# Differential attention in a diffusion trunk: heads skewed by one more, side work in a bank of its own

### Which function is being tuned?

```
q, k, v = split(h @ diff_w_in)            # 8 heads, 2 maps of 64 channels; v has 128
q, k = axial_rope(q), axial_rope(k)       # latent tokens only
k = concat(cache_k, k); v = concat(cache_v, v)     # 256 cached + 512 latent keys
p = softmax(q . k * scale)                # per map c = 0, 1
w = p[0] - lam * p[1]
o = w @ v
o = rms_norm(o, diff_subln) * (1 - lam_init)       # over the 128 channels of a head
y = o @ diff_w_out
```

### Which lines change?

The heads are skewed by one more. Before the first head the jobs of *two* heads are run (six, alternating between two places in PSUM, `diff_slot`), and inside head h TensorE runs the jobs of head h+2. What stood at the head's start for the next head now lies inside the tiles of head h: rotation of q in tile 0 and of k in tile 1 (`rotate`), turning v in tiles 2 and 3 (`turn_v`), and in tile 4 the means for the norm of head h-1 (`means`). All of these go through one bank of PSUM, `lone`, handed on by the semaphore `side_used`; to free it, the two score arrays lie side by side over three banks (`sc_of`), and the scores of a tile are five matmuls where they were four. The first scores of head h+1 are issued in tile 4 of head h. `qr`, `kr`, the turned v and the head's output exist twice.

On VectorE the copy of a tile's output (`copy_o`) moves behind the weights of the next tile. The norm is spread: reciprocal of head h-1 in tile 4 of head h, product and gain in tile 0 of head h+1, remainder in tile 2. On ScalarE the squares and the rounding of the output go to tile 1, the rounding of weights behind the exponentials of tiles 0, 2 and 4, the stores of k and v to tile 0 and the loads of the cache to tile 4. Arithmetic, weights and transfers are the same.

```diff
-        dq, dk, dv_t, dv_tok = [df(n, U) for n in ("q", "k", "v_t", "v_tok")]
+        dq, dk, dv_t = [df(n, U) for n in ("q", "k", "v_t")]
+        qr, kr, dv_tok = [[df(f"{n}{j}", U) for j in range(2)] for n in ("qr", "kr", "v_tok")]
...
-        qr, kr = df("qr", U), df("kr", U)
...
-        o_sb = hf[0]
+        o_sb = hf
...
+        sc_of = [banks[:, 1024 + NK * c:1024 + NK * (c + 1)] for c in range(2)]
+        lone = banks[:, 1024 + 2 * NK:3072]
...
+        def diff_slot(i):
+
+            return 3 if i < 6 and i % 2 else 0
...
+                    def project(a, b, h_at=None):
...
+                            j, r, ps = n % SLOTS, TILE_OF_JOB[n] % RAW, result[diff_slot(i)]
...
+                                if i >= 2:
+                                    pe.wait_ge(job_used, n if i >= 6 else n - 1)
...
+                        if sides[0]:
+                            pe.wait_ge(side_used, sides[0])
+                        sides[0] += 1
...
+                    def rotate(h, src, part):
...
+                        pe.wait_ge(job_used, n0 + 3 * h + part + 1)
+                        side_free()
+                        nc.tensor.matmul(lone, turn[:], src[:, 0:N_SAMPLE], start=True, stop=True).then_inc(rot_done, 1)
...
+                    def turn_v(h, a, b):
...
+                            mm = nc.tensor.transpose(lone[:, (c - a) * P:(c - a + 1) * P], dv_t[:, c * P:(c + 1) * P], ident[:])
+                        mm.then_inc(vt_done, 1)
...
+                            nc.tensor.matmul(sc_of[0][:, 512:768], q[top, at], kcache[top, :], start=True, stop=True).then_inc(shared_done, 1)
...
+                            pe.wait_ge(shared_done, 4 * h + tile + 1)
+                            mm = nc.tensor.matmul(sc_of[1][:, 0:256], q[low, at], k[low, 0:256], start=True, stop=True)
...
+                    def first_scores(h):
...
+                        pe.wait_ge(qk_ready, h + 1)
+                        pe.wait_ge(cache_landed[h % 2], 32 * (h // 2 + 1))
+                        scores_of(h, 0)
...
+                    def means(hd):
...
+                        pe.wait_ge(osq_done, hd + 1)
+                        side_free()
+                        nc.tensor.matmul(lone, ones_d[:], sq[0][:, 0:N_SAMPLE], start=True, stop=True)
+                        nc.tensor.matmul(acc[3][:, 896:1024], ones_d[:], sq[0][:, N_SAMPLE:T], start=True, stop=True).then_inc(oms_done, 1)
+
+                    project(0, 3 * KT, KT * split_norms[2 * layer])
+                    rotate(0, dq, 0)
+                    project(3 * KT, 4 * KT)
+                    rotate(0, dk, 1)
+                    project(4 * KT, 5 * KT)
+                    turn_v(0, 0, 4)
+                    project(5 * KT, 5 * KT + 4)
+                    turn_v(0, 4, 5)
+                    project(5 * KT + 4, 6 * KT)
+                    first_scores(0)
...
-                    job_steps(n0, 0, 3 * KT, 1, KT * split_norms[2 * layer])
...
+                    for h in range(HEADS):
+                        kcache, vcache = kc[h % 2], vc[h % 2]
+                        for tile in range(5):
+                            last = (h, tile) == (HEADS - 1, 4)
+                            if not last:
+                                pe.wait_ge(exp_done, 2 * qt + 2)
...
-                        tokens(acc[2], dv_t, 5).then_inc(v_turned, 1)
-                        nc.tensor.matmul(acc[1][:, 0:512], turn[:], dq[:, 0:512], start=True, stop=True)
-                        nc.tensor.matmul(acc[1][:, 512:1024], turn[:], dk[:, 0:512], start=True, stop=True).then_inc(rot_done, 1)
...
-                            pe.wait_ge(o_copied, qt)
-                            head_norm(hd, acc[3])
...
-                        scores_of(0, kcache)
...
+                                scores_of(h, tile + 1)
+                            elif not last:
+                                first_scores(h + 1)
                             if qt:
                                 pe.wait_ge(o_copied, qt)
-                            if tile == 0 and h:
-                                pe.wait_ge(osqrt_done, hd)
+                            if tile == 4 and h:
+                                means(HEADS + h - 1)
+                            elif tile < 4 and h + 1 < HEADS:
+                                if tile < 2:
+                                    rotate(h + 1, (dq, dk)[tile], tile)
+                                else:
+                                    turn_v(h + 1, *((0, 4), (4, 5))[tile - 2])
+                            pe.wait_ge(w_ready, qt + 1)
...
-                            if h + 1 < HEADS:
-
-                                job_steps(n0 + 3 * (h + 1), 5 * tile, min(5 * tile + 5, 3 * KT), 1)
+                            if h + 2 < HEADS:
+
+                                s0 = 3 * KT * (h + 2)
+                                project(s0 + 5 * tile, s0 + min(5 * tile + 5, 3 * KT))
...
-                    for part in range(3):
-                        ahead(n0 + part)
+                    for i in range(6):
+                        ahead(n0 + i)
...
+                        act.wait_ge(o_copied, 5 * (h + 1))
+                        nc.scalar.activation(sq[0][:], o_sb[h % 2][:, 0:T], ACT.Square).then_inc(osq_done, 1)
...
+                        act.wait_ge(oms_done, hd + 1)
+                        nc.scalar.activation(rstd[:, 0:N_SAMPLE], lone, ACT.Sqrt, bias=EPS, scale=float(KT)).then_inc(side_used, 1)
...
-                        if h:
-                            high_o(hd, h - 1)
-                            hd += 1
-                        exps(0)
...
+                            if tile == 4 and h:
+                                roots(HEADS + h - 1)
...
-                                exps(tile + 1)
+                                exps(h, tile + 1)
+                            elif h + 1 < HEADS:
+                                exps(h + 1, 0)
+                            if tile == 1 and h >= 2:
+                                high_o(HEADS + h - 2, h - 2)
+                            if tile == 1 and h:
+                                square(h - 1)
+                            if h + 2 < HEADS and tile % 2 == 0:
+                                ahead(n0 + 3 * (h + 2) + tile // 2)
...
+                    high_o(2 * HEADS - 2, HEADS - 2)
+                    square(HEADS - 1)
+                    roots(2 * HEADS - 1)
+                    high_o(2 * HEADS - 1, HEADS - 1)
...
+                        i = 3 * h + part
+                        dve.wait_ge(job_done, n0 + i + 1)
+                        if h and part == 1:
+                            dve.wait_ge(qk_ready, h)
+                        V.tensor_copy((dq, dk, dv_t)[part][:], result[diff_slot(i)]).then_inc(job_used, 1)
...
+                    def rotated(h, part):
...
+                        V.tensor_copy(out[:, N_SAMPLE:T], raw[:, N_SAMPLE:T])
...
+                        V.tensor_tensor(out[:, 0:N_SAMPLE], lone, sin[:], ALU.mult).then_inc(side_used, 1)
...
+                        ins = V.tensor_tensor(out[:, 0:N_SAMPLE], raw[:, 0:N_SAMPLE], out[:, 0:N_SAMPLE], ALU.add)
...
+                    def v_turned_in(h, a, b):
...
+                        V.tensor_copy(dv_tok[h % 2][:, a * P:b * P], lone[:, 0:(b - a) * P]).then_inc(side_used, 1)
...
+                        link(V.tensor_tensor(sq[1][:], o_sb[h % 2][:, 0:T], rstd[:], ALU.mult))
+                        V.tensor_scalar(sq[1][:], sq[1][:], small[:, 6:7], None, ALU.mult).then_inc(o_full, 1)
...
-                        if h:
-                            head_norm(hd, o_sb, small[:, 6:7], None)
-                        maxima(0)
...
+                            if tile:
+                                copy_o(h, tile - 1)
+                            elif h:
+                                copy_o(h - 1, 4)
                             if tile < 4:
-                                maxima(tile + 1)
-                            if h + 1 < HEADS and tile in (1, 3, 4):
-                                take(h + 1, tile // 2)
...
-                            V.tensor_copy(o_sb[:, tile * P:(tile + 1) * P], acc[3][:, 768:896]).then_inc(o_copied, 1)
+                                maxima(h, tile + 1)
+                            elif h + 1 < HEADS:
+                                maxima(h + 1, 0)
+                            if tile == 0 and h >= 2:
+                                normed(h - 2)
+                            if h + 1 < HEADS and tile < 4:
+                                if tile < 2:
+                                    rotated(h + 1, tile)
+                                else:
+                                    v_turned_in(h + 1, *((0, 4), (4, 5))[tile - 2])
+                            if tile == 2 and h >= 2:
+                                low_o(HEADS + h - 2, h - 2)
+                            if tile == 4 and h:
+                                inverse_root(HEADS + h - 1)
```

(2 more changed lines are left out.)

190 lines of the change are left out of this document (109 added, 81 removed).

### What did one profiled run look like?

The page is one execution under the profiler, slowest core; times in us unless marked ns, Lnnn a source line. Parts: engine busy times, 40 slices in busy tenths (PEclk is TensorE's granted clock), DMA queues, the critical chain, the costliest instruction groups (busy, mean ns, idle before and its releaser), DMA issues.

```text
span 3688.9 us, 53951 instructions
## 1 busy us (share of the span) xinstructions
PE 3245.2 (88%) x22936; PEld 3042.8 (82%) x22936; DVE 2109.4 (57%) x3798; ACT 1033.5 (28%) x1456; POOL 935.0 (25%) x388
## 2 busy tenths in 40 slices
PE   6899999889889788999987676668999997899998
PEld 3699989788888678999986565548999997799997
DVE  5485656366666527838535555543764762584963
ACT  2332332311111013323232232322322323332332
POOL 0132333311111022233441011102233333133343
PEclk8999999999999789999998889879999999999999
DMA  8233342211111013333331001001333333022222
GB/s 343 100 130 134 131 156 97 86 45 44 45 39 38 21 48 111 129 135 131 110 105 36 32 28 37 22 19 61 131 134 130 126 104 143 32 75 75 81 88 72
DMA packets 95855, 332.47 MB, mean 90 GB/s; under 512 B 11264, under 2 KB 19712, under 8 KB 94848
## 3 DMA queue, kind: packets, MB, share of 16 engines
q1 hardware_dynamic: 85104, 307.68, 24.1%
q10 hardware_dynamic: 10512, 21.34, 1.6%
...
## 4 chain that ended last, share of the span: by engine, by line
PE 77%; DVE 17%; ACT 3%; issue 1%; DMA 1%; SPq 0%; ACTq 0%; DVEq 0%
PE acc L395 51%; PE acc L412 10%; PE acc L379 3%; PE acc L423 3%; PE acc L470 2%; PE acc L573 2%; PE acc L574 2%; DVE hgrn_qf L1177 2%; DVE ffn_acc_v L1344 2%; PE acc L483 2%; DVE diff_prob L1281 1%; DVE ffn_acc_a L1344 1%; DVE ffn_sq L977 1%; DVE ffn_rstd L1013 1%; DVE h_lo L991 1%
## 5 line engine op out<-in xcount | busy, mean ns | idle before, releaser
L371 POOL TENSOR_TENSOR w_lo<-w_raw,w_hi 128x1024 fp32r<-128x1024 f32 x384 | 934.8, 2443 | 2718.1 <-ACT w_hi L707 2718.0
L395 PE MATMUL acc<-h_hi,w_hi 128*128 128x320 f32 x2816 | 662.6, 317 | 39.5 <-DVE h_lo L991 39.4
L395 PE MATMUL acc<-h_lo,w_hi 128*128 128x320 f32 x2816 | 645.6, 311 | 0.0
L395 PE MATMUL acc<-h_hi,w_lo 128*128 128x320 f32 x2816 | 645.5, 311 | 0.0
L1344 DVE SCALAR_TENSOR_TENSOR ffn_acc_v<-acc,ffn_conv,ffn_acc_v 128x441 f32<-128x441 f32 (+3 forms) x880 | 542.1, 616 | 90.0 <-ACT ffn_acc_v L918 90.0
L707 ACT ACTIVATE w_hi<-w_raw 128x1024 fp32r<-128x1024 f32 x384 | 402.3, 1054 | 664.2 <-PE acc L395 308.3
L1344 DVE SCALAR_TENSOR_TENSOR ffn_acc_a<-acc,ffn_conv,ffn_acc_a 128x441 f32<-128x441 f32 (+3 forms) x880 | 543.1, 617 | 50.0 <-ACT ffn_acc_a L918 40.9
L395 PEld LDWEIGHTS acc<-h_hi,w_hi 128*128 128x128 f32 x2816 | 468.2, 189 | 71.9 <-issue 53.2
L395 PEld LDWEIGHTS acc<-h_lo,w_hi 128*128 128x128 f32 x2816 | 474.9, 189 | 0.0
L395 PEld LDWEIGHTS acc<-h_hi,w_lo 128*128 128x128 f32 x2816 | 474.4, 189 | 0.0
L395 PE MATMUL acc<-g_hi,w_hi 128*128 128x320 f32 x1664 | 389.8, 316 | 45.8 <-DVE ffn_acc_a L1344 25.0
...
## 6 DMA issues: line engine op xcount, KB each, us to landing
...
```

Of the source, the lines that this page charges most:

```text
L371: nc.gpsimd.tensor_tensor(w_lo[t % RAW][:], w_raw[t % RAW][:], w_hi[n % SLOTS][:].bitcast(F32), ALU.subtract).then_inc(lo_done, 1)
L395: mm = nc.tensor.matmul(result[j][:, c0:c1], w[:, wk], h[:, c0:c1], start=(k == 0 and u == 0), stop=(k == nk - 1 and u == 2), skip_group_c ...
```

### How long did it take before?

| | |
|---|---|
| median of 3 runs | 3692.47 us (3684.87 to 3696.2) |
| the profiled execution's own time | 3690.77 us |
| its span | 3688.9 us |
| TensorE busy over the span | 88% |
| VectorE, ScalarE, GpSimd busy | 57%, 28%, 25% |
| mean granted TensorE clock | 0.943 of full speed |

### What did the forecast say?

TensorE's waits were taken to bound the attention stage: a steady head falls from 65.1 to 39.8 + 2.2 + 0.9 + 4.0 + 2.1 = 49.0 us, plus clock. The output projection starts 111 us earlier, giving 3580 from 3690.8; range 3540 to 3622.

### Faster or slower?

The edit saved 2.9% of the run time.

The changed kernel takes **3583.36 us** (median of 4 runs, 3581.72 to 3588.66); the kernel before, 3694.34 in the runs taken beside it. The ratio is 0.9705, with a 95% interval of 0.9693 to 0.9718. The forecast was 3580. The profiled execution took 3582.78 us, span 3581.0.

The account below looks back on a forecast made before the run.

Parts of the forecast that it names:

- Start: Ahead of head 0: three more projections, less removed waits and half clock, put the first exponentials 12 us later, at 2000.
- The small tile: Last tile of a steady head: TensorE is through after 6.2 us and waits 0.9 for the next head's exponentials, at 7.1.
- (c): Head's boundary: w starts late and the output copy behind it holds the rotation, 2.3 us idle, 4.0 with GpSimd's hold.
- Behind tile 2: Steady head: GpSimd's subtraction slows VectorE's last step of w, so TensorE waits 1.1 us.
- Behind tile 0: Steady head: GpSimd's subtraction slows VectorE's last step of w, so TensorE waits 1.0 us.
- The clock: Boundaries of heads 2 to 5: half clock behind the idle costs 2 us each, between ends of 0 and 4.75.
- Heads 0 and 1: First two heads: 43.2 us without the means of a norm, then 45.0 us without the boundary's wait.
- Heads 6 and 7: Last two heads, without projections, run at the chain of waits: 38 and 43 us, plus 4 for half clock.
- the 0.86 us waits: Before each tile's transposes TensorE waits 0.86 us for w; moving the output copy behind w removes this inside a head.
- GpSimd misses: Rival, chance 0.20: subtractions fall where VectorE works on PSUM or idles and the clock stays up; 3549 us.
- The waits stay: Rival, chance 0.18: half clock follows each boundary at its present price and transposes still wait 0.86 in four tiles; 3615 us.
- the clock gives it back: Rival, chance 0.04: sprinkled waits leave most of the stage at granted clock 0.50; 3790 us, slower than before.

Follow-up runs that it names:

- e6: Changed kernel with ScalarE rounding the next weights at other places, one tile behind w of tile 2 and two behind w of the small tile: 3562.8 us.
- e5: Changed kernel with TensorE's wait for the output's copy moved behind the rotations and v's turn, ahead of the transposes: 3575.8 us.
- e9: Changed kernel with both rotations and v's turn of the next head together in the first query tile instead of one in each of four tiles: 3644.9 us.
- e1: Changed kernel with VectorE again copying a tile's output before it starts the next tile's weights: 3586.1 us.

### Why was the prediction right, point by point?

The time was right (3580 forecast, 3583.4 measured), and so was the shape: heads of 49.4, the transposes' wait gone, one long wait released by the copy of the output, 376 us from the first exponentials to the output projection. The terms under it were not all right; that their errors cancel, to 1 us over the stage, is luck: heads 0 and 1 took 7.2 us more than forecast, heads 2 to 5 6.2 less, heads 6 and 7 2.0 less.

- **Start.** Forecast: first exponentials 12 us later, at 2000. They came at 2004.7, but layer 2's first product began at 1946.28 instead of 1941.23, 5.05 us later in code that the change doesn't touch. Inside the layer the move is 11.75.
- **A steady head.** Matmul work 39.8 forecast, 40.7 measured (e6). Copies of projections 2.2, measured 2.02. The small tile 0.9, measured 0.35. The boundary (c) 4.0, measured 3.71. Behind tile 2 1.1, measured 1.04. Behind tile 0 1.0, measured nothing: w of tile 1 is held there as forecast (3.05), but the half clock behind the boundary makes tile 0 longer by as much, so that TensorE's scores end only when the copy is done. In e5's two heads at full clock TensorE waits 0.30 there, with the rotation already behind it. The clock 2, measured 1.6 (42.33 busy against 40.74). The sum is 49.45 where 49.0 + 2 = 51 stood.
- **Heads 0 and 1.** Both were forecast without clock loss, and head 1 without (c); no reciprocal stands ahead of it. Counting from the end of the scores ahead of the boundary, head 0 took 46.7 (43.2 forecast; 2.5 of the difference are the half clock behind the 4.15 us wait for the first exponentials, granted 0.75 over 10 us), and head 1 48.8 (45.0). The step that failed is "head 1 starts without (c)": the last step of w was held there for 2.97 and the boundary waited 3.21. I had priced the reciprocal and GpSimd's hold as two terms that add up (2.3 + 1.7). In a steady head that was nearly right, 2.30 and 1.41 more; where the reciprocal is missing the hold alone makes nearly the whole wait.
- **Heads 6 and 7.** 85 forecast, 83.0 measured from the same point.
- **What covers w.** The prediction put the end of the 0.86 us waits down to the copy that "now stands behind w". e9 bears that out where w is not held: the pieces of side work are gone from tiles 1 to 3, tile 2 still has no wait ahead of its transposes, and tile 3, where GpSimd holds w (3.11), has 1.48. What the prediction did not have is a second cover, the pieces themselves. With the copy back (e1), the waits ahead of the transposes of tiles 1 to 3 are 0, 0.27 and 1.64, where the kernel before has 0.86, 0.86 and 1.93: the rotation (1.13) hides the first whole, and v's two pieces (0.65 and 0.33) take 0.59 and 0.29 off the others.
- **The clock.** 2 us per boundary, between ends of 0 and 4.75, was near the 1.6 measured; it was a choice between two rows, one of them misread. Behind the boundary 2153.3 to 2157.3 was granted 0.61 and the next 5 us 1.00, 1.6 of loss where the kernel before had 9.5 us at half clock. The row that spoke against half clock was the 3.61 before, after which the scores "ran at full speed (1.14)". Its next row and the stretch behind it say otherwise:

```profile
2110.18 0.81 PE L618 MATMUL acc<-diff_kc,diff_qr 64*128 64x256 f32 x4
```

```profile
2110.50:2118.50 8.00, 0.49 (x4) 0.00 (x0) 6.73 (x7) 3.76 (x6) 0.00 (x0) 0.50 0.03 8
```

  The clock fell there too, one us into the scores (the same four matmuls take 0.60 at full clock). The Trainium skill (TensorE: Matmul & The Clock Gate, Part 1) says that an idle array falls to the lower rate. The trace agrees: it fell at each of these boundaries. What did not come is the 9.5 us at half clock behind it, from which the 4.75 was made.
- **GpSimd.** The rule of the Trainium skill (GPSIMD Engine Reference, Key points) on steps "with two SBUF inputs" holds for the one-column product too: 1.58 instead of 0.16. The prediction let that cost "at most its own 0.2 us"; the step is held to the end of the subtraction whatever its own size, 1.4 us at each boundary.
- **The rivals.** "GpSimd misses" did not happen by itself; made to happen (e6), it gives 3562.8 and not 3549. The wait at the boundary is the 2.3 that it had (2.29), but two of the four steady heads still lose 1.6 us to the clock, and head 0 takes 45.5, over 2 more than its sum has. "The waits stay" and "the clock gives it back" did not happen.

Whether the 5 us of the start belong to the change at all was not tried; in the ten executions profiled with that code, layer 2's first product began between 1936.98 and 1946.28.
